# Modulation blocks spread over the tiles of the first projection, with the first norm merged into the setup

## The chip, the cores and the metric

The kernel runs on one core of one Trainium2 chip. The metric is the device time of one execution in microseconds (us), as a median of several runs. The engines are named as the profile names them: PE is TensorE (PEld its weight loads), DVE is VectorE, ACT is ScalarE, POOL is GpSimd, SP is SyncE. SPq and PEq stand for the sequencers of SP and PE, "bank" for a PSUM bank.

## What is computed

Four transformer-like layers on 256 tokens (and 256 context tokens in the first two layers) of width 1024, all in float32. The change touches only the start of the first block: the modulation vectors of two layers, the first norm, and the first input projection.

```python
for layer in range(DEPTH):                      # DEPTH = 2
    mod_l = (silu(c) @ w_ada[layer] + b_ada[layer])[:, None, :]
    mod_c = silu(c_ctx) @ w_ada[layer] + b_ada[layer]
    sh1_l, sc1_l, g1_l, sh2_l, sc2_l, g2_l = split(mod_l, 6, axis=-1)   # c likewise
    h_l = modulate(x_l, sh1_l, sc1_l)           # rms_norm(x) * (1 + scale) + shift
    h_c = modulate(x_c, sh1_c, sc1_c)
    y_l, y_c = even_mixer(h_l, h_c, ...)        # layer 0; layer 1: odd_mixer
    x_l = x_l + g1_l * y_l
    x_l = x_l + g2_l * conv_ffn(modulate(x_l, sh2_l, sc2_l), ...)
```

`w_ada` is 1024 x 6144 per layer, 48 MB of float32 for both. Only `sh1` and `sc1` of layer 0 (a third of layer 0's columns, a sixth of all) are needed by the first norm; the other parts are first read after the even mixer.

## The kernel before

The program is a row of stages. Each stage is one block: within it the engines run their own instruction lists and meet by semaphores, and at its end all engines meet at a barrier. The start of the program, in order:

1. `setup_stage` (L1791). SP loads the parameters, the constants, a table for a later layer ("early") and x, and the first five chunks of `w_ada`. All compute engines wait for the four first loads together (`setup_dma.at(64)`). POOL writes a small bias table (`rpb_rows`) to DRAM and waits for it at the end of the stage, and also stores `dist_rows`, which is wanted many stages later.
2. `modulation_stage(m, 0)` and `modulation_stage(m, 1)` (L1862). `w_ada` comes in 48 chunks of 1 MB (24 blocks of 512 output columns, two chunks each), through a ring of five slots in `work`. For a block PE runs eight matmuls (L1899) with the 128x32 silu of c as stationary operand; four column groups of 32 of the array take turns, so that a block lands in one PSUM bank. ACT copies the bank (L1909), and PE adds up the four groups and turns the row into columns with four small matmuls (L1888, "fold"), one block behind. The bias is added by DVE once per layer (L1928). POOL loads the neighbourhood bias in 32 small DMAs in stage 0, and DVE masks it in stage 1 (L1924). SP starts the loads of the first three weight chunks of the projection at the end of stage 1.
3. `norm_stage` (L308): ACT squares, PE sums, ACT root, DVE reciprocal, then DVE scales (L346) and ACT shifts (L330) in 16 halves.
4. `even_mixer` (L1989) begins with `project_stage` (L361) on 16 tiles of 128 features x 512 tokens. PE's list for its turn i is: the product of tile i (16 matmul records of L1950), the sums of squares of tile i-1 (L404), and for tiles 8 to 15 the rotation of tile i-3 (L412). ACT squares tile i and takes the root of tile i-1 (L423, L430). DVE's turn i is: reciprocal and scaling of tile i (L441, L448), then the three rotary operations of tile i-2 (L460, L463, L465). DVE's turn i-1 can start only when the sums of tile i-1 are there, that is after the product of tile i. Weights come through `ring`, three slots of 1 MB, two tiles per chunk, refilled by SP as products end.
5. `product_stage` (L259) makes the values, and attention follows.

PSUM in `project_stage`: banks 0 to 2 hold products, 3 and 4 sums, 5 and 6 rotations.

## Time and profile before

| | us |
|---|---|
| median of 3 runs | 2585.78 |
| lowest, highest | 2576.2, 2588.4 |
| the profiled execution, its own time | 2580.33 |
| its span on the profile's time axis | 2578.5 |
| mean granted PE clock over the span | 0.906 |
| first matmul of the first modulation stage | 30.16 |
| first matmul of the norm | 190.21 |
| first matmul of the projection | 212.27 |
| first matmul of the product stage after it | 353.59 |

Times of rows are counted from the start of the span. An idle time stands in brackets before a row, with what ended it.
### The profile page before, as it was taken

What the parts mean: (1) busy time and instruction counts of PE and PEld (TensorE: products, weight loads), DVE (VectorE), ACT (ScalarE), POOL (GpSimd) and SP (SyncE); (2) the same over time, 40 slices, a digit from 0 to 9 for tenths busy, and PEclk for the clock granted to TensorE, in tenths of its full rate; (3) what the DMA queues carried; (4) which work ended last, traced back from release to release, by engine and by line L of the source; (5) the groups of instructions that cost most, each with busy time, mean ns of one, the idle gap of its engine ahead of it and who ended that gap; (6) DMA issues with size and microseconds to landing.
All of it is one profiled execution on the core that took longest, in us unless ns stands there. A gap on an engine that the chain in (4) does not pass through costs nothing. (4 is left out here: it accounts for less than half of the span.)

```text
span 2578.5 us, 30737 instructions
## 1 busy us (share of the span) xinstructions
PE 2230.3 (86%) x11838; PEld 1747.9 (68%) x11838; DVE 1303.8 (51%) x1920; ACT 939.5 (36%) x1456; POOL 23.8 (1%) x42
## 2 busy tenths in 40 slices
PE   2788978797999996967899876979998889999998
PEld 0233434666888874735799762769997767878886
DVE  0004534436534525334675418346646548888886
ACT  0012103624323312121554211534434336667674
POOL 3000000000000000000000000000000000000000
PEclk8568989998999997978999987589999979999999
DMA  9990111012322321302355240015543338888885
GB/s 285 318 393 33 65 48 51 1 65 82 115 75 96 123 82 49 115 9 89 131 179 199 96 151 0 17 66 178 197 163 132 131 114 303 301 307 308 295 302 187
DMA packets 53078, 377.25 MB, mean 146 GB/s; under 512 B 6448, under 2 KB 9520, under 8 KB 11248
## 3 DMA queue, kind: packets, MB, share of 16 engines
q1 hardware_dynamic: 48272, 367.71, 39.7%
q0 software_dynamic: 2624, 6.04, 1.1%
q10 hardware_dynamic: 2080, 2.10, 0.3%
q8 instruction: 69, 1.13, 0.2%
q14 instruction: 33, 0.27, 0.0%
HBM read 370.84 MB, written 4.98 MB: 146 GB/s over the span
## 5 line engine op out<-in xcount | busy, mean ns | idle before, releaser
L1681 DVE TENSOR_TENSOR own_w_low<-ring,own_w_high 128x1024 fp32r<-128x1024 f32 (+1 forms) x240 | 308.8, 1327 | 51.0 <-ACT own_w_high L1613 50.6
L1613 ACT ACTIVATE own_w_high<-ring 128x1024 fp32r<-128x1024 f32 (+1 forms) x240 | 261.3, 1138 | 98.6 <-DMA ring<-in_down 42.8
L1950 PE MATMUL bank<-h_act,ring 128*128 128x256 f32 (+1 forms) x784 | 243.3, 469 | 34.8 <-PEq L314 23.2
L1950 PEld LDWEIGHTS bank<-h_act,ring 128*128 128x128 f32 x784 | 153.0, 196 | 118.8 <-issue 104.5
L721 PE MATMUL bank<-h_high_ffn,w_high_ffn 128*128 128x256 f32 x704 | 201.0, 285 | 19.1 <-DVE h_low_ffn L871 19.1
L722 PE MATMUL bank<-h_low_ffn,w_high_ffn 128*128 128x256 f32 x704 | 200.6, 285 | 0.0
L723 PE MATMUL bank<-h_high_ffn,w_low_ffn 128*128 128x256 f32 x704 | 200.5, 285 | 0.0
L714 DVE TENSOR_TENSOR w_low_ffn<-ring,w_high_ffn 128x1024 fp32r<-128x1024 f32 (+1 forms) x120 | 159.2, 1328 | 79.7 <-ACT w_high_ffn L711 79.7
L711 ACT ACTIVATE w_high_ffn<-ring 128x1024 fp32r<-128x1024 f32 (+1 forms) x120 | 136.8, 1142 | 153.0 <-PE bank L723 147.2
L441 DVE RECIPROCAL scr<-scr 128x512 f32<-128x512 f32 (+3 forms) x39 | 108.4, 2781 | 120.6 <-ACT scr L430 120.6
L721 PE MATMUL bank<-h_high_wide,w_high_wide 128*128 128x512 f32 x352 | 137.9, 392 | 14.6 <-DVE h_low_wide L1053 14.6
L721 PEld LDWEIGHTS bank<-h_high_ffn,w_high_ffn 128*128 128x128 f32 x704 | 136.7, 194 | 19.8 <-DVE w_low_ffn L714 19.8
L1481 PE MATMUL bank<-own_w_high,own_x_high 128*128 128x512 f32 (+1 forms) x384 | 147.5, 384 | 0.0
L1483 PE MATMUL bank<-own_w_low,own_x_high 128*128 128x512 f32 (+1 forms) x384 | 143.1, 373 | 0.0
L1482 PE MATMUL bank<-own_w_high,own_x_low 128*128 128x512 f32 (+1 forms) x384 | 143.0, 372 | 0.0
L723 PE MATMUL bank<-h_high_wide,w_low_wide 128*128 128x512 f32 x352 | 137.7, 391 | 0.0
L722 PE MATMUL bank<-h_low_wide,w_high_wide 128*128 128x512 f32 x352 | 137.7, 391 | 0.0
L722 PEld LDWEIGHTS bank<-h_low_ffn,w_high_ffn 128*128 128x128 f32 x704 | 136.7, 194 | 0.0
L723 PEld LDWEIGHTS bank<-h_high_ffn,w_low_ffn 128*128 128x128 f32 x704 | 136.6, 194 | 0.0
L1899 PE MATMUL bank<-work,vals 128*32 128x512 f32 x384 | 77.7, 923 | 60.1 <-DMA work<-in_ada 46.6
L711 ACT ACTIVATE w_high_wide<-ring 128x1024 fp32r<-128x1024 f32 (+1 forms) x60 | 68.5, 1143 | 134.2 <-PE bank L723 133.9
L721 PE MATMUL bank<-y_high_ffn,w_high_ffn 128*128 128x256 f32 x352 | 99.6, 283 | 0.0
(322 smaller groups left out, 4541.1 us busy)
## 6 DMA issues: line engine op xcount, KB each, us to landing
ring<-in_up SPq DMA_DIRECT2D x132, 1024.0 KB, 4.9
ring<-in_down SPq DMA_DIRECT2D x48, 1408.0 KB, 6.2
work<-in_ada SPq DMA_DIRECT2D x48, 1024.0 KB, 10.1
ring<-in_in_e SPq DMA_DIRECT2D x12, 1024.0 KB, 4.9
ring<-in_in_c SPq DMA_DIRECT2D x12, 1024.0 KB, 4.8
ring<-in_up0a SPq DMA_DIRECT2D x11, 1024.0 KB, 4.8
ring<-in_up0b SPq DMA_DIRECT2D x11, 1024.0 KB, 5.0
ring<-in_in_o SPq DMA_DIRECT2D x10, 1024.0 KB, 4.8
```

Of the source, the lines that this page charges most:

```text
L441: m.vstep.step(dve, dve.reciprocal(rstd[0:r, b, 0:w], root[0:r, b, 0:w]))
L711: return act.activation(self.w_high[:, u % UNITS, 0:self.width], self.raw(u), ACT.Copy)
L714: return dve.tensor_tensor(self.w_low[:, u % UNITS, 0:self.width], self.raw(u), self.w_high[:, u % UNITS, 0:self.width].bitcast(F32), ALU. ...
L721: pe.matmul(out, self.w_high[:, b, w], high, start=start, stop=False)
L722: pe.matmul(out, self.w_high[:, b, w], low, start=False, stop=False)
L723: return pe.matmul(out, self.w_low[:, b, w], high, start=False, stop=stop)
L1481: pe.matmul(out, high, w_high, start=start, stop=False)
L1482: pe.matmul(out, low, w_high, start=False, stop=False)
L1483: return pe.matmul(out, high, w_low, start=False, stop=stop)
L1613: act.activation(s.w_high[:, c % BUFFERS, a * w:(a + 1) * w], m.slot(c)[:, a * w:(a + 1) * w], ACT.Copy)\
L1681: dve.tensor_tensor(s.w_low[:, c % BUFFERS, a * w:(a + 1) * w], m.slot(c)[:, a * w:(a + 1) * w], s.w_high[:, c % BUFFERS, a * w:(a + 1) * ...
L1950: last = pe.matmul(bank[:, 0:tokens], w[:, j * P:(j + 1) * P], m.h[:, j, 0:tokens], start=(j == 0), stop=(j == KT - 1))
```

## The change

`setup_stage`, both `modulation_stage`s and the first `norm_stage` become one `first_stage`. It loads parameters, x, constants and four blocks (eight chunks) of `w_ada` in this order, then "early", three projection chunks and two more blocks. Each load has a semaphore of its own, so that ACT and PE start the norm as soon as x and the constants are there. The norm now scales x by the reciprocal root alone, and gain and shift are applied at the end, the token half by ACT and the context half by DVE, when blocks 0 to 3 are folded and added. `dist_rows` is stored as before, but after the rest; the wait for `rpb_rows` and the 32 bias loads move to POOL's list in `project_stage`, behind waits for both stores, and the mask moves to the head of the product stage.

The other 20 blocks run in `project_stage`. `during[i]` names the blocks of turn i: block i+4 for turns 0 to 17, and blocks 22 and 23 in turn 18. At the end of its turn PE folds the block before (`ada_fold`) and multiplies the new one (`ada_rows`); ACT copies at the end of its turn (`ada_copy`); DVE adds (`ada_add`) the block of the turn before at the end of its own turn. All folds write one bank (7), all rows one bank (6), so rotations of up to 256 columns share bank 5, and one rotation waits for DVE to be done with the one before. Blocks 4 and up go through four slots, two blocks, refilled by SP.

```diff
-def project_stage(m, tiles, frees, ones, inv_width, clear=()):
+def project_stage(m, tiles, frees, ones, inv_width, clear=(), ada=(), aside=None):
...
+    rope_bank = lambda q, w: (m.bank[5][:, q % 2 * TOK:q % 2 * TOK + w] if w <= TOK else m.bank[5 + q % 2][:, 0:w])
+    row_bank, fold_bank = m.bank[6], m.bank[7]
+    during = [[b for b in ada if min(b - ada[0], n + 2) == i] for i in range(n + 3)]
...
+                for i in range(n + 3):
+                    if i + 1 in frees:
+                        m.refill_one(sp, frees.index(i + 1), m.product_ready, i + 1)
+                    for b in during[i]:
+                        refill_ada(m, sp, b)
...
+            if aside:
+                aside(m, pool)
...
-                    if q >= 2:
+                    w = t["turn"][3]
+                    if w <= TOK and q >= 1:
+                        pe.wait_ge(*m.rope_done.at(q))
+                    elif q >= 2:
                         pe.wait_ge(*m.rope_done.at(q - 1))
-                    w = t["turn"][3]
-                    pe.matmul(m.bank[5 + q % 2][0:t["rows"], 0:w], t["turn"][0], t["normed"][:, 0:w],
+                    pe.matmul(rope_bank(q, w)[0:t["rows"], :], t["turn"][0], t["normed"][:, 0:w],
                               start=True, stop=True).then_inc(m.rope_ready.sem, 1)
+                for b in during[i]:
+                    if b > ada[0]:
+                        ada_fold(m, pe, b - 1, fold_bank)
+                    ada_rows(m, pe, b, row_bank)
+            if ada:
+                ada_fold(m, pe, ada[-1], fold_bank)
...
+                for b in during[i]:
+                    ada_copy(m, act, b, row_bank)
+            for b in during[n + 1] + during[n + 2]:
+                ada_copy(m, act, b, row_bank)
...
+                for b in during[i - 1] if i else ():
+                    ada_add(m, dve, b, fold_bank)
+            for b in during[n + 2]:
+                ada_add(m, dve, b, fold_bank)
...
+def load_ada(m, sp, b):
+
+    for c in (2 * b, 2 * b + 1):
+        sp.dma_start(ada_slot(m, c), m.dram["ada"][c]).then_inc(ada_landing(m, c)[0], 16)
+
+
+def refill_ada(m, sp, b):
+
+    if b + 2 < ADA_BLOCKS:
+        sp.wait_ge(*m.row_ready.at(b + 1))
+        load_ada(m, sp, b + 2)
+
+
+def ada_rows(m, pe, b, bank):
+
+    for k in range(KT):
+        c = 2 * b + k // 4
+        if k % 4 == 0:
+            pe.wait_ge(*ada_landing(m, c))
+        q = 32 * (k % 4)
+        last = pe.matmul(bank[q:q + 32, :], m.silu[:, k, :], ada_slot(m, c)[:, k % 4 * 512:(k % 4 + 1) * 512],
+                         start=(k < 4), stop=(k >= 4))
+    last.then_inc(m.row_ready.sem, 1)
+
+
+def ada_copy(m, act, b, bank):
+
+    act.wait_ge(*m.row_ready.at(b + 1))
+    if b >= 2:
+        act.wait_ge(*m.mod_folded.at(b - 1))
+    act.activation(m.rows[:, b % 2, :], bank[:, :], ACT.Copy).then_inc(m.row_copied.sem, 1)
+
+
+def ada_fold(m, pe, b, bank):
+
+    pe.wait_ge(*m.row_copied.at(b + 1))
+    if b:
+        pe.wait_ge(*m.mod_ready.at(b))
+    for q in range(4):
+        at = 8 * b + 2 * q
+        last = pe.matmul(bank[:, at:at + 2], m.rows[:, b % 2, q * P:(q + 1) * P], m.c("fold"), start=True, stop=True)
+    last.then_inc(m.mod_folded.sem, 1)
+
+
+def ada_add(m, dve, b, bank):
+
+    dve.wait_ge(*m.mod_folded.at(b + 1))
+    one = 1.0 if b % 12 in (2, 3, 8, 9) else 0.0
+    dve.scalar_tensor_tensor(out=m.mod[:, 4 * b:4 * b + 4, :],
+                             in0=bank[:, 8 * b:8 * b + 8].rearrange("p (i s) -> p i s", s=2), scalar=one,
+                             in1=m.p("b_ada", 4 * b, 4).unsqueeze(2).to_broadcast([P, 4, 2]),
+                             op0=ALU.add, op1=ALU.add).then_inc(m.mod_ready.sem, 1)
+
+
+def first_stage(m, gain, shift):
...
-            sp.dma_start(m.par[:, :], m.dram["par"]).then_inc(m.setup_dma.sem, 16)
-            sp.dma_start(m.con[:, :], m.dram["con"]).then_inc(m.setup_dma.sem, 16)
-            sp.dma_start(early, m.dram["early"]).then_inc(m.setup_dma.sem, 16)
-            sp.dma_start(m.x[:, :, :].rearrange("p k t -> p (k t)"), m.dram["x"]).then_inc(m.setup_dma.sem, 16)
-            for g in range(ADA_RING):
-                load_ada(m, sp, g)
+            sp.dma_start(m.par[:, :], m.dram["par"]).then_inc(m.par_landed.sem, 16)
+            sp.dma_start(m.x[:, :, :].rearrange("p k t -> p (k t)"), m.dram["x"]).then_inc(m.x_landed.sem, 16)
+            sp.dma_start(m.con[:, :], m.dram["con"]).then_inc(m.con_landed.sem, 16)
+            for b in range(ADA_FIRST):
+                load_ada(m, sp, b)
+            sp.dma_start(early, m.dram["early"]).then_inc(m.early_landed.sem, 16)
+            for g in range(RING):
+                m.load_chunk(sp, g)
+            for b in range(2, ADA_FIRST):
+                refill_ada(m, sp, b)
...
+            for b in range(ADA_FIRST):
+                ada_copy(m, act, b, m.bank[b])
+            act.wait_ge(*m.mod_ready.at(ADA_FIRST))
+            for k in range(KT):
+                act.wait_ge(*m.norm_scaled.at(k + 1))
+                hk = m.h[:, k, 0:TOK]
+                act.activation(hk, hk, ACT.Identity, bias=shift(k, 0), scale=gain(k, 0)).then_inc(m.h_ready.sem, 1)
             act.wait_ge(*m.setup_pe.at(2))
-            act.activation(m.small[:, 38:40], m.bank[6][:, 0:2], ACT.Exp).then_inc(m.silu_c.sem, 1)
+            act.activation(m.small[:, 38:40], m.bank[6][:, 0:2], ACT.Exp).then_inc(m.lam_ready.sem, 1)
...
+            pe.wait_ge(*m.con_landed.at(16))
+            for k in range(KT):
+                pe.wait_ge(*m.norm_square.at(k + 1))
+                pe.matmul(norm_bank[:, :], m.c("ones"), sq[:, k % 2, :],
+                          start=(k == 0), stop=(k == KT - 1)).then_inc(m.norm_sum.sem, 1)
+            pe.wait_ge(*m.setup_dve.at(1))
+            pe.matmul(m.bank[6][:, 0:2], m.c("ones", rows=64), lam, start=True, stop=True)
+            pe.wait_ge(*m.silu_c.at(1))
+            for b in range(ADA_FIRST):
+                ada_rows(m, pe, b, m.bank[b])
+                if b >= 1:
+                    ada_fold(m, pe, b - 1, fold_bank)
+            ada_fold(m, pe, ADA_FIRST - 1, fold_bank)
+            pe.wait_ge(*m.early_landed.at(16))
             pe.matmul(m.bank[7][0:8, :], m.p("relb", rows=32), early[0:32, 0:512], start=True, stop=True)\
-              .then_inc(m.setup_pe.sem, 1)
-            pe.wait_ge(*m.setup_dve.at(1))
-            pe.matmul(m.bank[6][:, 0:2], m.c("ones", rows=64), lam, start=True, stop=True).then_inc(m.setup_pe.sem, 1)
+              .then_inc(m.setup_pe.sem, 2)
...
+            dve.wait_ge(*m.norm_root.at(1))
+            m.vstep.step(dve, dve.reciprocal(rstd, root))
+            for k in range(KT):
+                dve.tensor_tensor(m.h[:, k, :], m.x[:, k, :], rstd, ALU.mult).then_inc(m.norm_scaled.sem, 1)
+            for b in range(ADA_FIRST):
+                ada_add(m, dve, b, fold_bank)
+            dve.wait_ge(*m.mod_ready.at(ADA_FIRST))
+            dve.wait_ge(*m.norm_scaled.at(KT))
+            for k in range(KT):
+                hk = m.h[:, k, TOK:TT]
+                dve.tensor_scalar(hk, hk, gain(k, 1), shift(k, 1), ALU.mult, ALU.add)
+            dve.wait_ge(*m.setup_pe.at(2))
...
+                  ada=range(ADA_FIRST, ADA_BLOCKS), aside=load_neighbour_bias)
...
-        setup_stage(m)
-        modulation_stage(m, 0)
-        modulation_stage(m, 1)
-        norm_stage(m, TT, column(0, 1), column(0, 0))
+        m.open_modulation()
+        first_stage(m, column(0, 1), column(0, 0))
```

PE's list in the projection, from the product of tile 2 (bank0 holds the product, bank3 and bank4 the sums, bank6 the rows of a modulation block, bank7 the folds). Before:

```order
L1950 MATMUL bank0<-h_act,ring 128x512 [waits tile_normed]
L1950 MATMUL bank0<-h_act,ring 128x512 x7
L404 MATMUL bank3<-scr0,con 128x512 [waits root_ready,squares_ready]
L1950 MATMUL bank1<-h_act,ring 128x512 [waits tile_normed,chunk_landed2]
L1950 MATMUL bank1<-h_act,ring 128x512 x7
L404 MATMUL bank4<-scr0,con 128x512 [waits root_ready,squares_ready]
```

The same place now, up to the product of tile 3:

```order
L2050 MATMUL bank0<-h_act,ring 128x512 [waits tile_normed]
L2050 MATMUL bank0<-h_act,ring 128x512 x7
L439 MATMUL bank3<-scr0,con 128x512 [waits root_ready,squares_ready]
L1895 MATMUL bank7<-con,ada_rows 128x2 [waits mod_ready,row_copied]
L1895 MATMUL bank7<-con,ada_rows 128x2 x3
L1875 MATMUL bank6<-ada_more,silu_c_rows 32x512 [waits ada_landed6]
L1875 MATMUL bank6<-ada_more,silu_c_rows 32x512 x3
L1875 MATMUL bank6<-ada_more,silu_c_rows 32x512 [waits ada_landed7]
L1875 MATMUL bank6<-ada_more,silu_c_rows 32x512 x3
L2050 MATMUL bank1<-h_act,ring 128x512 [waits tile_normed,chunk_landed2]
```

Between the sums of tile 1 and the product of tile 3 now stand a fold (of block 5) that waits for `mod_ready` and `row_copied`, and the rows of block 6.

DVE's list at the same place, the turns of tiles 1 to 3 (L441 is the reciprocal, L448 the scaling of the product). Before:

```order
L441 RECIPROCAL scr0<-scr0 128x512 [waits root_ready]
L448 SCALAR_TENSOR_TENSOR work0<-bank1,par,scr0 128x512 [waits vector_step]
L441 RECIPROCAL scr0<-scr0 128x512 [waits root_ready]
L448 SCALAR_TENSOR_TENSOR work0<-bank2,par,scr0 128x512 [waits vector_step]
L441 RECIPROCAL scr0<-scr0 128x512 [waits root_ready]
L448 SCALAR_TENSOR_TENSOR work0<-bank0,par,scr0 128x512 [waits vector_step]
```

Now:

```order
L488 RECIPROCAL scr0<-scr0 128x512 [waits root_ready]
L495 SCALAR_TENSOR_TENSOR work0<-bank1,par,scr0 128x512 [waits vector_step]
L1903 SCALAR_TENSOR_TENSOR mod<-bank7,par 128x8 [waits mod_folded]
L488 RECIPROCAL scr0<-scr0 128x512 [waits root_ready]
L495 SCALAR_TENSOR_TENSOR work0<-bank2,par,scr0 128x512 [waits vector_step]
L1903 SCALAR_TENSOR_TENSOR mod<-bank7,par 128x8 [waits mod_folded]
L488 RECIPROCAL scr0<-scr0 128x512 [waits root_ready]
L495 SCALAR_TENSOR_TENSOR work0<-bank0,par,scr0 128x512 [waits vector_step]
```

The addition of a block (L1903) stands behind the reciprocal and the scaling of a tile. The first of these rows adds block 4, in the turn of tile 1.

SP's list at the start of the program. Before:

```order
L1800 DMA par<-in_par 128x1108
L1801 DMA con<-in_con 128x2797
L1802 DMA vals<-in_early 128x1024
L1803 DMA x_resid<-in_x 128x4096
L1858 DMA work<-in_ada 128x2048 x5
```

Now:

```order
L1923 DMA par<-in_par 128x1108
L1924 DMA x_resid<-in_x 128x4096
L1925 DMA con<-in_con 128x2797
L1858 DMA work<-in_ada 128x2048 x6
L1858 DMA ada_more<-in_ada 128x2048 x2
L1928 DMA vals<-in_early 128x1024
L260 DMA ring<-in_in_e 128x2048 x3
```

Eight chunks of `w_ada` are issued at once instead of five, without a barrier behind them, and the projection's first chunks follow them.

## Rows read from the trace of the kernel before

**Rows 1.** The page's groups: busy us, mean ns, idle before and what ended most.

```profile
L1899 PE MATMUL bank<-work,vals 128*32 128x512 f32 x384 | 77.7, 923 | 60.1 <-DMA work<-in_ada 46.6
```

**Rows 2.** DMA issues of the first 40 us: size of one, us from issue to landing.

```profile
work<-in_ada SPq DMA_DIRECT2D x8, 1024.0 KB, 26.0
x_resid<-in_x SPq DMA_DIRECT2D x1, 2048.0 KB, 13.1
...
rpb_rows<-vals POOLq DMA_DIRECT2D x1, 1792.0 KB, 22.8
con<-in_con SPq DMA_DIRECT2D x1, 1398.5 KB, 6.7
...
par<-in_par SPq DMA_DIRECT2D x1, 554.0 KB, 3.7
```

**Rows 3.** Busy time by stretch; last three numbers: granted clock, DMA share, GB/s.

```profile
2.40:30.00 27.60, 2.39 (x4) 0.60 (x4) 1.94 (x10) 1.84 (x4) 2.82 (x2) 1.00 1.01 397
30.00:58.00 28.00, 8.56 (x48) 2.74 (x48) 0.00 (x0) 1.20 (x2) 19.52 (x32) 0.73 0.91 217
```

**Rows 4.** Timeline (start, us) of modulation blocks, at either clock.

```profile
98.85 1.87 PE L1888 MATMUL bank<-con,scr 128*128 128x2 f32 x8
...
100.66 1.94 PE L1899 MATMUL bank<-work,vals 128*32 128x512 f32 x8
...
111.04 1.06 PE L1888 MATMUL bank<-con,scr 128*128 128x2 f32 x8
...
112.03 1.06 PE L1899 MATMUL bank<-work,vals 128*32 128x512 f32 x8
```

**Rows 5.** Timeline of the norm's end and the projection's start.

```profile
199.50 1.28 ACT L323 ACT_TABLE_LOAD   x1
...
205.43 6.49 ACT L330 ACTIVATE h_act<-h_act,mod 128x256 f32<-128x256 f32 x16 [3.94 <-DVE h_act L346]
212.27 16.26 PE L1950 MATMUL bank<-h_act,ring 128*128 128x512 f32 x32 [11.61 <-PEq L314]
```

**Rows 6.** Timeline of one unrotated turn of the projection.

```profile
244.68 7.03 PE L1950 MATMUL bank<-h_act,ring 128*128 128x512 f32 x16
...
251.54 1.02 PE L404 MATMUL bank<-scr,con 128*128 128x512 f32 x2
```

**Rows 7.** Timeline of one rotated turn: from the sums to DVE's last operation.

```profile
305.62 1.02 PE L404 MATMUL bank<-scr,con 128*128 128x512 f32 x2
...
306.68 0.69 ACT L430 ACTIVATE scr<-bank,con 128x512 f32<-128x512 f32 x1 [0.26 <-PE bank L404]
...
307.40 3.35 DVE L441 RECIPROCAL scr<-scr 128x512 f32<-128x512 f32 x1 [3.58 <-ACT scr L430]
310.79 0.75 DVE L448 SCALAR_TENSOR_TENSOR work<-bank,par,scr 128x512 f32<-128x512 f32 x1
...
312.24 0.42 DVE L465 TENSOR_TENSOR work<-work,scr 128x256 f32<-128x256 f32 x1
```

**Rows 8.** Timeline of PE after idle times of 4 to 5 us.

```profile
345.43 1.19 PE L412 MATMUL bank<-work,con 128*128 128x256 f32 x2 [4.44 <-DVE work L465]
...
353.59 29.32 PE L1964 MATMUL bank<-ring,h_act 128*128 128x512 f32 x64 [1.79 <-PEq L378]
...
387.91 12.48 PE L1964 MATMUL bank<-ring,h_act 128*128 128x512 f32 x25 [5.00 <-DMA ring<-in_in_e]
...
1158.65 3.79 PE L2217 MATMUL bank<-con,work 128*128 128x128 f32 x16 [5.28 <-DVE work L2237]
```

**Rows 9.** Stretches as in rows 3, around these places and in the low stretch.

```profile
43.00:111.00 68.00, 35.44 (x152) 13.45 (x152) 0.00 (x0) 3.58 (x6) 7.08 (x12) 0.50 0.85 257
216.90:343.10 126.20, 124.09 (x295) 55.74 (x294) 64.89 (x41) 20.55 (x32) 0.00 (x0) 1.00 0.19 67
343.20:356.80 13.60, 5.59 (x8) 2.51 (x9) 9.39 (x16) 0.00 (x0) 0.00 (x0) 0.50 0.00 0
...
387.90:390.90 3.00, 2.99 (x4) 1.45 (x5) 0.00 (x0) 0.00 (x0) 0.00 (x0) 0.50 0.56 235
```

More of the change, by code:

```diff
@@ L38 @@
 RING = 3
-ADA_RING = 5
+ADA_BLOCKS = 24
+ADA_FIRST = 4
+ADA_SLOTS = 8
 SLOT = 22 * P
@@ L171, in __init__ @@
         self.h_ready = signal("h_ready")
-        self.setup_dma = signal("setup_dma")
+        self.par_landed = signal("par_landed")
+        self.con_landed = signal("con_landed")
+        self.x_landed = signal("x_landed")
+        self.early_landed = signal("early_landed")
+        self.silu_cleared = signal("silu_cleared")
+        self.lam_ready = signal("lam_ready")
+        self.mod_folded = signal("mod_folded")
+        self.mod_ready = signal("mod_ready")
         self.table_ready = signal("table_ready")
@@ L203, in __init__ @@
         self.landed = [signal(f"chunk_landed{i}") for i in range(RING)]
-        self.ada_landed = [signal(f"ada_landed{i}") for i in range(ADA_RING)]
+        self.ada_landed = [signal(f"ada_landed{i}") for i in range(ADA_SLOTS)]
         self.vstep = Chain(stack.enter_context(nc.semaphore("vector_step")))
@@ L221, in open_scratch, with open_modulation @@
         self.scr = sb("scr", 12 * TT)
+    def open_modulation(self):
+        self.more = self.scratch.enter_context(self.nc.sbuf_tensor("ada_more", [P, 2 * 2048], F32))
+        self.rows = self.scratch.enter_context(self.nc.sbuf_tensor("ada_rows", [P, 2, 512], F32))
     def close_scratch(self):
@@ L245, in load_chunk, with refill_one @@
         sp.dma_start(self.ring[:, g % RING, 0:w], self.dram[name][i]).then_inc(self.landed[g % RING].sem, 16)
+    def refill_one(self, sp, k, signal, value):
+        if self.chunk + k + RING < len(self.order):
+            sp.wait_ge(*signal.at(value))
+            self.load_chunk(sp, self.chunk + k + RING)
     def refill(self, sp, frees):
@@ L287, in _ @@
         def _(dve):
+            if prelude:
+                prelude(m, dve)
             for i, (_, _, engine, take) in enumerate(items):
@@ L381, in _ @@
         def _(sp):
-            m.refill(sp, [(m.product_ready, k) for k in frees])
+            if not ada:
+                m.refill(sp, [(m.product_ready, k) for k in frees])
+            else:
+                for i in range(n + 3):
[3 more added lines that the diff above has]
+                        refill_ada(m, sp, b)
         @block.gpsimd
         def _(pool):
+            if aside:
+                aside(m, pool)
             for i, ap in enumerate(clear):
@@ L459, in _ @@
                     wide = lambda ap: ap[0:r, :].unsqueeze(1).to_broadcast([r, g, TOK])
-                    dve.tensor_tensor(three(side[0:r, q % 2, 0:w]), three(m.bank[5 + q % 2][0:r, 0:w]),
+                    dve.tensor_tensor(three(side[0:r, q % 2, 0:w]), three(rope_bank(q, w)[0:r, :]),
                                       wide(sin), ALU.mult)
@@ L1784, in route_stage, with ada_slot, ada_landing @@
     m.tok_norm.advance(1)
-def setup_stage(m):
+def ada_slot(m, c):
+    if c < 4:
+        return m.work[:, c * 2048:(c + 1) * 2048]
+    i = c % 4
+    return m.work[:, (4 + i) * 2048:(5 + i) * 2048] if i < 2 else m.more[:, (i - 2) * 2048:(i - 1) * 2048]
+def ada_landing(m, c):
+    return (m.ada_landed[c].sem, 16) if c < 4 else (m.ada_landed[4 + c % 4].sem, 16 * (c // 4))
+def load_ada(m, sp, b):
[35 more added lines that the diff above has]
+def first_stage(m, gain, shift):
     nc = m.nc
@@ L1795, in setup_stage @@
     lam = m.small[0:64, 36:38]
+    sq = m.scr[:, 0:2 * TT].rearrange("p (b t) -> p b t", b=2)
+    root, rstd = m.scr[:, 2 * TT:3 * TT], m.scr[:, 3 * TT:4 * TT]
+    fold_bank, norm_bank = m.bank[4], m.bank[5]
     with nc.Block(no_gpsimd_drain=True) as block:
@@ new lines, in _ @@
+            act.activation(m.silu[:, :, 0:2], m.p("c").rearrange("p (k s) -> p k s", k=KT), ACT.Silu)\
+               .then_inc(m.silu_c.sem, 1)
+            act.wait_ge(*m.x_landed.at(16))
+            for k in range(KT):
+                if k >= 2:
+                    act.wait_ge(*m.norm_sum.at(k - 1))
+                act.activation(sq[:, k % 2, :], m.x[:, k, :], ACT.Square).then_inc(m.norm_square.sem, 1)
+            act.wait_ge(*m.con_landed.at(16))
+            act.wait_ge(*m.norm_sum.at(KT))
@@ new lines, in _ @@
+            act.activation(root, norm_bank[:, :], ACT.Sqrt, bias=m.c("eps"), scale=1.0 / D).then_inc(m.norm_root.sem, 1)
+            for b in range(ADA_FIRST):
[5 more added lines that the diff above has]
+                act.activation(hk, hk, ACT.Identity, bias=shift(k, 0), scale=gain(k, 0)).then_inc(m.h_ready.sem, 1)
@@ new lines, in first_stage, with load_neighbour_bias @@
+    m.norm_square.advance(KT)
+    m.norm_sum.advance(KT)
+    m.norm_root.advance(1)
+    m.norm_scaled.advance(KT)
+    m.h_ready.advance(KT)
+def load_neighbour_bias(m, pool):
+    na = m.bias[:, :].rearrange("p (h t r c) -> p h t r c", h=8, t=2, r=4)
+    pool.wait_ge(*m.rpb_stored.at(16))
+    pool.wait_ge(*m.table_stored.at(16))
+    for load in range(32):
+        t, par, h = load // 16, load // 8 % 2, load % 8
+        pool.dma_start(na[64 * par:64 * par + 64, h, t, :, :],
+                       bass.AP(m.rpb_rows, h * 896 + (3 - 2 * t - par) * P + 63,
+                               [[56 * P - 1, 64], [P, 4], [1, GRID_W]])).then_inc(m.bias_loaded.sem, 16)
@@ L1945, in feature_tile, with mask_neighbour_bias @@
+def mask_neighbour_bias(m, dve):
+    dve.wait_ge(*m.bias_loaded.at(512))
+    rows = m.bias[:, :].rearrange("p (g c) -> p g c", c=GRID_W)
+    m.vstep.step(dve, dve.tensor_tensor(rows, rows, m.c("namask").unsqueeze(1).to_broadcast([P, 64, GRID_W]), ALU.add))
 def feature_tile(m, k, tokens):
```

95 lines of the change are left out of this document (10 added, 85 removed).

## The prediction

> **What bounds the kernel now.** I read the page first, then the timeline of the first 400 us, the DMA issues, and the busy time by stretch. Before the projection the kernel fetches 48 MB of `w_ada`, and PE mostly waits for it: the modulation's matmuls are busy for 77.7 us, and PE stood idle for 60.1 us before them, 46.6 us of it for `work<-in_ada` [rows 1]. The projection begins at 212.27 us [rows 5]. From there to the product stage at 353.59 us [rows 8], 141.3 us, PE is the bound: 124.1 us busy in 126.2 at a granted clock of 1.00 [rows 9], the eight products of a tile taking 7.03 us and its sums 1.02 [rows 6]. Meanwhile the DMA share is 0.19 [rows 9]. So a wait for transfers stands beside a stretch in which the transfers have room and PE has none. What counts is PE's own list there, and what its new rows wait for.
>
> **What comes earlier.** The head of the program, up to the first product, is bound by DMA now. To be landed before block 3 can be multiplied: 554 + 2048 + 1398.5 + 8 x 1024 = 12192.5 KB, and beside it the `rpb_rows` store of 1792 KB [rows 2]; together 14.32 MB. From 2.4 to 30 us the queues moved 397 GB/s [rows 3], store included: 36.1 us, so the last chunk lands at 38.5 us. The norm hides under it: squares and sums (PE has the constants at about 13 us), root, reciprocal and scaling would, by the durations of the old norm, be through by about 35 us. Behind the last chunk, at the lower clock, since PE mostly waited: its four matmuls 1.94, fold of block 2 1.87, the addition and handovers 0.4, fold of block 3 1.87 [rows 4], addition 0.3, eight shifts by 6.49 / 16 = 0.41, so 3.25, a table load 1.28 [rows 5], the exponential and its two DVE operations 0.5, handovers 0.6, barrier 0.35. Sum 12.4. The projection starts at 51 us, **161 us earlier**. Bounds: at 415 GB/s or 370 GB/s the landing moves by 3 us, and full clock in the folds takes off 3: 156 to 165 us.
>
> **What the projection gets.** At full clock a fold costs 0.98 us from its start to that of the rows (111.04 to 112.03), and the two chunks of a block about 1.9 [rows 4]: 2.9 us for each of 20 blocks on the engine that is the bound, 58 us. The 20 copies on ACT and 20 additions on DVE fit between their tiles. The loads need 2 MB of `w_ada` and half a chunk of weights per turn, 2.6 MB, and get at least the 217 GB/s which all queues had in the worst stretch, while the POOL stores ran [rows 3]: 12 us, less than a turn will turn out to take.
>
> **The wait that the order brings.** In PE's turn i the fold of block i+3 waits for `mod_ready` at i+3, that is for the addition of block i+2. DVE makes that addition at the end of its own turn i-1, behind the reciprocal and the scaling of tile i-1. And these can't begin before PE's sums of tile i-1, which stand in PE's turn i, directly ahead of the fold. So from turn 2 on PE issues the sums and then stands still until the whole chain is through: root, reciprocal, scaling, rotation, addition. Counted from the start of the sums at 305.62, the scaling ends at 311.54, 5.9 us later; with a rotation the last operation ends at 312.66, 7.0 later [rows 7]. Plus addition and handover 0.2 to 0.3: the fold starts 6.15 or 7.3 us behind the start of the sums, of which PE is busy for 1.02 (with a rotation 1.45). **Stall 5.1 us** in turns 2 to 10, 5.85 in turns 11 to 16: 46 + 35 = 81 us, and 3 us in turns 17 and 18, where only rotation and addition stand ahead. 84 us together. Before, PE filled exactly this time with the product of the next tile: 6.86 us from the start of the product to that of the sums [rows 6]. Queued behind the fold are the rows of the next block, the next product, and by it ACT and DVE; nobody gets ahead.
>
> The tail gives something back: before, PE idled 4.44 us [rows 8] and some 4 us more for DVE there, and the last blocks fill that, 8.4 us. A last copy, fold and addition add 2. At full clock the projection then takes 141.3 + 58 + 84 - 8.4 + 2 = 277 us.
>
> **The clock.** It won't stay full. After 4.44 us idle the rotation of two records took 1.19 us, at a clock of 0.50; after 5.00 us idle (387.91) the clock was 0.50 for the next 3.0 us, and the product stage after the tail again began at 0.50 until 356.8 [rows 8, 9]. So each of some 17 stalls gives the next work half speed: first the fold (1.87 in place of 0.98) and rows (1.94 a chunk in place of 1.06 [rows 4]), then part of the product. Folds and rows alone don't bring the clock back quickly: from 43 to 111 us, with PE busy for 35 us of 68, it stayed at 0.50 [rows 9]. The work behind an idle time stayed at half speed for 3.0 us (387.9 to 390.9), 3.2 (353.59 to 356.8) and 4.6 (212.27 to 216.9) [rows 5, 8, 9]. I take the fold's 1.9 us and then 3.0 to 4.6 us, 4.9 to 6.5 in all, which costs half of itself, 2.5 to 3.3. As folds stand between the stall and the product, I take the upper end: 17 x 3.3 = 56 us. Projection 333 us, **192 us longer** than before. Bounds 0 (the clock stays) and 4 us a turn: 277 to 345 us.
>
> The Trainium skill would price this lower: its page "TensorE: Matmul & The Clock Gate", section "The HAM clock gate (the "warmup" mystery)", says to model the ramp penalty as under 1% of a typical kernel's span. By that the term is at most 25.8 us in place of 56, and the sum 2580 us, no change. The 1.19 us rotation after 4.44 us of idle [rows 8] is what speaks for counting it turn by turn; the rule is the third rival below.
>
> **The sum.** Span 2578.5 - 161 + 192 = 2609.5, plus the 1.8 us that the profiled execution has around its span: 2611 against its own 2580.3. The median shown is 5.5 us above that execution, so the median would be at 2611 to 2617; I take 2614. What follows the projection is unchanged: the mask on DVE stands ahead of its first move there, and PE's first product covers it.
>
> **Rivals.**
> 1. The clock comes back while the rows run, or just behind them. Then a turn costs 2.3 us, not 3.3: projection 277 + 40 = 317, 2594 to 2600. For it: the fold at 111.04 and the rows behind it did run at full clock in the modulation [rows 4]. Against: the low stretch [rows 9]. 13%.
> 2. The clock stays full over stalls of 5.1 us. Then 277: 2578.5 - 161 + 135.7 + 1.8 = **2555**, the other side. It decides when the clock costs less than 1.5 us a turn. For: each stall lies between some 10 us of work without a gap. Against: three idle times of 4.4 to 5.3 us in rows 8, the two whose clock the stretches show both at 0.50. 6%.
> 3. The ramp costs at most 26 us in all: 2580. 6%.
> 4. The fold doesn't wait (I misjudge which addition it needs): 141.3 + 58 - 8.4 + 2 = 193, so 2470. The order of DVE's list, with the addition of block 4 behind the reciprocal of tile 1, speaks against. 3%.
> 5. The loads come late: while `dist_rows` is stored, now at about 48 us and on, a turn waits for `work<-in_ada` on top. At 217 GB/s [rows 3] and 6.3 MB due in the first three turns, some 10 to 20 us: 2630. 6%.
>
> The forecast itself: 66%. Faster than 2573 has rivals 2 and 4 and a little more, 0.12; within 0.5% (2573 to 2599), about what a measurement of this kernel can tell from no change, rival 3, most of rival 1 and the low edge of the forecast, 0.14; slower 0.74. The range takes the forecast with its bounds for start and clock and nearly all of rival 1: 2588 to 2632.
>
> **What would show it.** The first product at 48 to 54 us. In each turn from 2 on an idle time of PE of about 5 us (5.9 with rotations) before the fold's matmuls, ended by DVE's addition to `mod`; turns of 19 to 21 us in place of 7.7 and 8.2; fold groups of 1.87 us; a clock that falls and rises once a turn, mean 0.7 or so in the projection. Projection 325 to 340 us. If PE isn't idle before the folds, step "the wait" is wrong; if it is, but folds take 1.06, the clock step is; if the idle time ends with `work<-in_ada`, rival 5 holds. If the first product is later than 56 us, the head is mis-sized.

## The result and the profile after

The changed kernel takes 2631.45 us (median of 4 runs, 2626.59 to 2634.36), the kernel before in the same session 2587.09: a ratio of **1.0178 (1.0145 to 1.0211)**, slower by 46 us (44 by the medians). The profiled execution took 2630.81 us against 2580.33 before, 50.5 us more. The forecast said 2614, a median 28 us above that of before, and 31 us more for the profiled execution.

The page, sections 1, 2 and 5 of after (busy time; tenths in 40 slices; groups):

```profile
span 2629.0 us, 30759 instructions
...
PE 2266.6 (86%) x11838; PEld 1767.5 (67%) x11838; DVE 1306.1 (50%) x1938; ACT 938.3 (36%) x1449; POOL 23.9 (1%) x42
...
PEclk8787769988999998877999987579999979999999
...
L1895 PE MATMUL bank<-con,ada_rows 128*128 128x2 f32 x192 | 39.9, 330 | 85.6 <-DVE mod L1903 84.2
```

The folds now have 85.6 us of idle time before them, 84.2 of it for DVE's additions to `mod`. Where PE stood idle for 60.1 us before the modulation's rows [rows 1], it now waits for `w_ada` once, for 1.8 us, between 50 and 420 us. The start, by the timeline of after:

```profile
13.07 9.39 PE L1976 MATMUL bank<-scr,con 128*128 128x512 f32 x16 [13.07 <-DMA con<-in_con]
...
37.38 3.64 PE L1875 MATMUL bank<-ada_more,silu_c_rows 128*32 128x512 f32 x16
...
42.37 1.02 PE L1895 MATMUL bank<-con,ada_rows 128*128 128x2 f32 x8 [0.35 <-DVE mod L1903]
...
50.13 9.36 PE L2050 MATMUL bank<-h_act,ring 128*128 128x512 f32 x16 [5.78 <-PEq L1919]
...
90.42 1.94 PE L1875 MATMUL bank<-work,silu_c_rows 128*32 128x512 f32 x8 [1.78 <-DMA work<-in_ada]
```

The last chunk of block 3 ends PE's rows at 41 us, and the first product stands at 50.13 in place of 212.27 [rows 5]. One unrotated turn of the projection (to be held against [rows 6]), and the middle of a rotated one (against [rows 7]):

```profile
139.03 1.02 PE L439 MATMUL bank<-scr,con 128*128 128x512 f32 x2
...
140.80 3.35 DVE L488 RECIPROCAL scr<-scr 128x512 f32<-128x512 f32 x1 [15.32 <-ACT scr L473]
144.19 0.75 DVE L495 SCALAR_TENSOR_TENSOR work<-bank,par,scr 128x512 f32<-128x512 f32 x1
144.86 0.15 DVE L1903 SCALAR_TENSOR_TENSOR mod<-bank,par 128x8 f32<-128x8 f32 x1
...
145.16 1.84 PE L1895 MATMUL bank<-con,ada_rows 128*128 128x2 f32 x8 [5.12 <-DVE mod L1903]
146.93 3.55 PE L1875 MATMUL bank<-ada_more,silu_c_rows 128*32 128x512 f32 x16
...
150.41 7.13 PE L2050 MATMUL bank<-h_act,ring 128*128 128x512 f32 x16
...
157.38 1.02 PE L439 MATMUL bank<-scr,con 128*128 128x512 f32 x2
...
300.08 1.84 PE L1895 MATMUL bank<-con,ada_rows 128*128 128x2 f32 x8 [5.81 <-DVE mod L1903]
301.85 3.64 PE L1875 MATMUL bank<-ada_more,silu_c_rows 128*32 128x512 f32 x16
305.42 8.04 PE L2050 MATMUL bank<-h_act,ring 128*128 128x512 f32 x16
```

PE ends the sums and then idles 5.12 us while DVE makes the reciprocal (3.35), the scaling (0.75) and, last, the addition of 0.15 us for which the fold waits. Fold and rows then take 1.84 and 3.55 us, the durations of the lower clock [rows 4]. The product here was back at 7.13 us. The unrotated turns alternate: in every second one the product took 7.13 to 7.28, in the others, as in all rotated turns, it was still slow at its start and took 8.03 to 8.78. The waits of after between 50 and 420 us (in total, times, longest), and the stretch of the projection (columns as in [rows 3]):

```profile
PE bank L1895 <- DVE mod L1903: 83.9, 17, 5.8
...
POOL bias L2029 <- DMA dist_rows<-vals: 47.9, 1, 47.9
```

```profile
50.00:384.00 334.00, 246.08 (x785) 106.71 (x785) 76.48 (x77) 33.77 (x53) 19.63 (x32) 0.76 0.49 159
```

A mean of 0.76 between the levels 1.00 and 0.50 means 0.48 of 334 us at the lower one, 160 us.

**Where the time stands.** The same instruction in both traces, in us from the start:

| place | before | after | after minus before |
|---|---|---|---|
| first product of the projection | 212.27 | 50.13 | -162.1 |
| product stage behind it | 353.59 | 383.98 | +30.4 |
| narrow matmuls of a later mixer, start | 1484.4 | 1520.2 | +35.8 |
| the same, end | 1510.0 | 1550.8 | +40.8 |
| a later attention stage, start | 1636.2 | 1679.2 | +43.0 |
| the same, end | 1700.0 | 1751.7 | +51.7 |
| end of the span | 2578.5 | 2629.0 | +50.5 |

Up to the product stage the forecast's +31 is +30.4. The other 20.1 us come behind it, in stages that the prediction called unchanged.

### The profile page after: what moved, and what is told of

Same layout as the page of the kernel before. It is cut to its first block and busy times, and to the rows that moved or that the text cites. A ratio compares the mean times of both kernels' runs of the same rounds, so it can differ in the third digit from the quotient of the medians.

```text
span 2629.0 us, 30759 instructions
## 1 busy us (share of the span) xinstructions
PE 2266.6 (86%) x11838; PEld 1767.5 (67%) x11838; DVE 1306.1 (50%) x1938; ACT 938.3 (36%) x1449; POOL 23.9 (1%) x42
## 5 line engine op out<-in xcount | busy, mean ns | idle before, releaser
L2050 PE MATMUL bank<-h_act,ring 128*128 128x256 f32 (+1 forms) x784 | 256.0, 486 | 29.3 <-PEq L337 11.6
L1895 PE MATMUL bank<-con,ada_rows 128*128 128x2 f32 x192 | 39.9, 330 | 85.6 <-DVE mod L1903 84.2
L1895 PEld LDWEIGHTS bank<-con,ada_rows 128*128 128x128 f32 x192 | 38.5, 297 | 104.4 <-issue 99.5
```

Source lines behind the costliest of these rows:

```text
L2050: last = pe.matmul(bank[:, 0:tokens], w[:, j * P:(j + 1) * P], m.h[:, j, 0:tokens], start=(j == 0), stop=(j == KT - 1))
```

## The experiments

### The order of DVE's list: `add_first`

Only the place of the addition changes:

```
             for i in range(n + 3):
+                for b in during[i - 1] if i else ():
+                    ada_add(m, dve, b, fold_bank)
                 if i < n:
...
-                for b in during[i - 1] if i else ():
-                    ada_add(m, dve, b, fold_bank)
```

> The changed kernel with one thing moved: DVE makes the addition of a modulation block at the head of its turn, ahead of the reciprocal of the tile, and no longer behind it. Same work, same waits on PE. Theory A (order): PE's fold waits only because the addition stands behind a chain that starts with PE's own sums. Then the 84 us of idle time before the folds go, and with them the falls of the clock, 50 to 56 us: the projection takes 193 to 200 us in place of 334, the whole kernel 2490 to 2500 us, about 3.5% under the kernel before. Rival B (load): folds and four-column rows between the tiles hold the clock low by themselves. Then only the idle time goes: projection near 250, kernel near 2548. Rival C (DVE is too full): the fold waits for something else on DVE, the projection stays above 300 us.

Measured: 2513.87 us (2510.5 to 2517.7), ratio 0.9702 (0.9672 to 0.9732). Two lines turn 1.8% slower into 3.0% faster: the wait was the order of the list and nothing in the data. But the projection took 216.0 us, more than the 193 to 200 that I gave it, and the kernel lies above its range too. Timeline and stretch of this kernel:

```profile
80.24 0.95 PE L1895 MATMUL bank<-con,ada_rows 128*128 128x2 f32 x8
84.32 1.94 PE L1875 MATMUL bank<-work,silu_c_rows 128*32 128x512 f32 x8 [3.13 <-DMA work<-in_ada]
90.86 1.94 PE L1875 MATMUL bank<-work,silu_c_rows 128*32 128x512 f32 x8 [4.60 <-DMA work<-in_ada]
...
129.91 1.93 PE L1875 MATMUL bank<-ada_more,silu_c_rows 128*32 128x512 f32 x8 [3.77 <-DMA ada_more<-in_ada]
```

```profile
50.00:267.00 217.00, 198.39 (x785) 89.08 (x786) 76.81 (x78) 33.80 (x53) 19.52 (x32) 0.92 0.76 244
```

The fold follows the sums at once and takes 0.95 us. Now the next resource shows: the faster turns want more bytes per microsecond, and PE waits for `w_ada` while POOL's store and loads run. That is what rival 5 said of the changed kernel, where it cost only one wait of 1.8 us.

### What the clock costs: `fill`

The wait stays; PE runs eleven matmuls in it, whose results nothing uses, into a product bank that is free by then:

```
+                if ada and 2 <= i <= n:
+                    pe.wait_ge(*m.tile_normed.at(i - 1))
+                    for _ in range(11):
+                        pe.matmul(m.bank[(i + 1) % 3][:, 0:TOK], m.c("ones"), m.h[:, 0, 0:TOK], start=True, stop=True)
```

> The changed kernel with eleven matmuls of 128 x 256 (0.43 us each at full clock, 4.7 us) added in turns 2 to 16 between sums and fold; their results are used by nobody. PE is busy while it would have waited for DVE. Theory A: the clock no longer falls, so the added work makes the kernel faster: turns of 16.0 and 17.2 us in place of 19.3 and 20.5, projection 280 to 287 us in place of 334, kernel about 2580 us. It measures the clock's part of the loss alone, since the wait for DVE stays. Rival B (folds and rows hold the clock low): the fillers run at half speed too, 9.4 us, longer than the wait: projection above 400 us. Rival D (the clock costs little): no change, 2625 to 2640.

Measured: 2577.8 us (2570.93 to 2590.0), ratio 0.9954 (0.9935 to 0.9973). A turn, and the stretch of the projection:

```profile
98.83 1.02 PE L439 MATMUL bank<-scr,con 128*128 128x512 f32 x2
99.69 4.91 PE L454 MATMUL bank<-h_act,con 128*128 128x256 f32 x22
104.97 1.02 PE L1899 MATMUL bank<-con,ada_rows 128*128 128x2 f32 x8 [0.37 <-DVE mod L1907]
105.92 1.93 PE L1879 MATMUL bank<-ada_more,silu_c_rows 128*32 128x512 f32 x16
107.77 7.13 PE L2054 MATMUL bank<-h_act,ring 128*128 128x512 f32 x16
114.75 1.02 PE L439 MATMUL bank<-scr,con 128*128 128x512 f32 x2
```

```profile
50.00:334.00 284.00, 266.69 (x1114) 148.60 (x1112) 76.27 (x76) 33.79 (x53) 19.52 (x32) 0.97 0.58 187
```

The fold starts 6.14 us behind the sums, as it did in after (145.16 - 139.03 = 6.13): the wait is untouched. But in this turn everything behind it runs at full clock, and the projection takes 285.4 us in place of 333.9. By starts of the sums, the eight unrotated turns from 98.83 to 226.16 take 15.92 us each; in after, those from 100.91 to 251.85 take 18.87. The rotated ones take 17.04 in place of 20.48. So the lower clock costs 2.95 and 3.44 us a turn, 48.4 us in all. That is a lower bound: a mean of 0.97 still leaves some 17 of the 284 us at the lower level, behind the late loads of turn 2 and in the tail. Work added without use made the kernel 54 us faster by the medians. The profiled executions differ by 58.6 us: 48.4 in the projection, 9.2 in the stages behind it, where the clock differs too, and 1.0 ahead of it.

This also settles the third rival. The Trainium skill ("TensorE: Matmul & The Clock Gate", section "The HAM clock gate (the "warmup" mystery)") has the ramp penalty under 1% of a typical kernel's span. Here one stage pays 48.4 us, 1.8% of 2629, so the trace doesn't agree where that is used, as in the rival, for a stall that comes once a tile.

### The shared bank of the rotations: `ropes`, `both`, `before_shared`

The changed kernel gives banks 6 and 7 to rows and folds, and rotations of up to 256 columns share bank 5, in stages without blocks too. My prediction passed over this. `ropes` is the changed kernel with both banks back in the stages without blocks:

```
-    rope_bank = lambda q, w: (m.bank[5][:, q % 2 * TOK:q % 2 * TOK + w] if w <= TOK else m.bank[5 + q % 2][:, 0:w])
+    rope_bank = lambda q, w: (m.bank[5][:, q % 2 * TOK:q % 2 * TOK + w] if ada else m.bank[5 + q % 2][:, 0:w])
...
-                    if w <= TOK and q >= 1:
+                    if ada and q >= 1:
                         pe.wait_ge(*m.rope_done.at(q))
```

> The changed kernel with one part undone: in the stages without modulation blocks a rotation alternates again between banks 5 and 6 and waits for the last but one. In the first projection nothing differs. Theory E: the 18 to 20 us that the changed kernel loses behind its product stage come from the shared bank, directly (2.6 us in the tail of the second projection, some more in the later ones) and through the clock: 2610 to 2622 us, and 15 us or more between the two kernels' later parts go. Rival F: the later loss is the luck of the clock in stages that stand at its edge, and only the direct waits, 3 to 6 us, go: 2624 to 2630.

Measured: 2629.75 us (2626.6 to 2639.8), ratio 1.0158 (1.0132 to 1.0184), whose interval overlaps that of the changed kernel. The traces are finer than the medians: what follows the first projection takes 2241.4 us in place of 2245.0. Where it comes from is seen at the end of a later projection, in the timeline of after and then of before:

```profile
1057.49 1.19 PE L449 MATMUL bank<-work,con 128*128 128x256 f32 x2 [3.98 <-DVE work L512]
1060.08 1.19 PE L449 MATMUL bank<-work,con 128*128 128x256 f32 x2 [1.40 <-DVE work L512]
1062.91 1.41 PE L2064 MATMUL bank<-ring,h_act 128*128 128x128 f32 x5 [1.64 <-PEq L404]
```

```profile
1025.21 1.19 PE L412 MATMUL bank<-work,con 128*128 128x256 f32 x2 [3.98 <-DVE work L465]
1028.04 2.26 PE L1964 MATMUL bank<-ring,h_act 128*128 128x128 f32 x9 [1.64 <-PEq L378]
```

With one bank the last rotation waits for DVE's last operation on the one before; with two it doesn't, and the stage ends 2.6 us sooner (5.42 against 2.83 us from the first of these rows to the product).

`both` joins `ropes` and `add_first`:

> Additions first, and rotations on banks of their own in the stages without blocks. Theory A and E: 2475 to 2485 us. A with rival F: 2485 to 2497. It is the version that should beat both kernels.

Measured: 2511.68 us (2507.4 to 2514.07), ratio 0.9699 (0.9669 to 0.9728): above both ranges that I gave it, since the projection again took longer (215.4 us), and 2 us from `add_first`, inside the spread of either. `before_shared` puts the shared bank of the changed kernel, its choice by width and its wait, into the kernel before, and nothing else:

```
+    rope_bank = lambda q, w: (m.bank[5][:, q % 2 * TOK:q % 2 * TOK + w] if w <= TOK else m.bank[5 + q % 2][:, 0:w])
...
+                    if w <= TOK and q >= 1:
+                        pe.wait_ge(*m.rope_done.at(q))
```

> The kernel before with one part of the change: rotations of up to 256 columns share bank 5 and wait for the one before. Theory J: this costs 1.5 to 2.6 us directly in the tail of each projection but the first, where the DVE chain covers most, 4 to 7 us in all: ratio 1.0015 to 1.003. Rival F: nothing measurable, under 1 us. If the ratio is above 1.005 the shared bank also moves the clock of the later stages.

Measured: 2589.85 us (2582.54 to 2602.07), ratio 1.0012 (0.9995 to 1.0029). By medians the effect is 3 us with an interval from -1 to +8: not told from zero. By the trace its first projection took 143.9 us in place of 141.3, and it stands 4.2 us further behind before at the narrow matmuls that follow below. So the shared bank is real and small, 3.6 to 4.2 us behind the product stage, and leaves some 16 of the 20 us open.

### The head without the overlap: `head_alone`

The new first stage, but blocks 4 to 23 in a stage of their own between it and the projection, which is then as before:

```
+def rest_stage(m):
...
+            for b in rest:
+                ada_rows(m, pe, b, rows[b % 2])
+                if b > ADA_FIRST:
+                    ada_fold(m, pe, b - 1, folds)
...
         first_stage(m, column(0, 1), column(0, 0))
+        rest_stage(m)
         even_mixer(m)
```

> One part of the change alone: the new first stage as it is, but blocks 4 to 23 in a stage of their own between it and the projection (same rows, copies, folds and additions, two row banks), and the projection without any block. Theory A: the stage is bound by the loads, 40 MB behind the 18 MB of the head at about 400 GB/s, or by rows and fold at the lower clock, 5.5 us a block: the projection starts at 158 to 170 us and takes 141 us as before, kernel 2540 to 2560 us. The difference to the kernel before, 35 to 50 us, is what merging setup and norm into the loads is worth; the rest of the gain of the earlier start was only bought by putting blocks between the tiles. Rival G: the head is what pays and spreading the blocks gives nothing: as fast as the kernel with the additions first, 2514 us or less.

Measured: 2569.59 us (2560.23 to 2579.78), ratio 0.9933 (0.9913 to 0.9952). The projection starts at 187.4 us, and the kernel ends, later than I gave it. Its waits and its stretch from 50 us:

```profile
PE bank L1875 <- DMA work<-in_ada: 30.4, 11, 11.1
```

```profile
50.00:187.00 137.00, 94.69 (x480) 36.82 (x480) 3.29 (x20) 11.95 (x20) 0.00 (x0) 0.61 0.86 309
```

Alone the 20 blocks mostly wait for their loads: 30.4 us for these and 17.2 for those to `ada_more`, at a DMA share of 0.86 and 309 GB/s. PE is busy for 94.7 of the 137 us at a mean clock of 0.61, so the lower clock has a share that no run separates. The new head is worth 25 us (212.3 - 187.4) at the start of the projection, and 18.7 us of the kernel's median. At 2569.59 against 2513.87 of `add_first`, spreading the blocks does pay. The rest of the 162 us is not saved work but work moved to where transfers have room, and it is won only if PE's list has no new wait there.

### The loads and stores under the projection: `spread`

`both`, with POOL's transfers moved apart from the first turns:

```
     pool.wait_ge(*m.rpb_stored.at(16))
-    pool.wait_ge(*m.table_stored.at(16))
+    pool.wait_ge(*m.product_ready.at(4))
...
+    pool.wait_ge(*m.product_ready.at(10))
+    pool.dma_start(m.dist_rows.ap().rearrange("c h j -> h c j"), table.unsqueeze(1).to_broadcast([8, P, 512]))\
```

> Additions first and own rotation banks, and POOL's transfers moved: the 32 bias loads wait for the product of tile 4 and the store of dist_rows for the bias loads and the product of tile 10. With the additions first the projection took 216 us, not 193 to 200, with PE waiting for w_ada in turns 2, 5 and a few more. Theory H: the two POOL transfers run back to back at the start of the projection and take the bandwidth that the blocks need; spaced out, the double buffer absorbs them: projection 200 to 207 us, kernel 2495 to 2503 us. Rival I: they cost the same wherever they stand, since a turn of 10.8 us needs 2.6 MB anyway: 2508 to 2515 us.

Measured: **2502.47 us** (2498.33 to 2506.49), ratio 0.9682 (0.9654 to 0.9711), the best of those timed in several runs. The projection takes 208.0 us in place of 215.4. A turn:

```profile
98.22 1.02 PE L439 MATMUL bank<-scr,con 128*128 128x512 f32 x2
99.08 0.95 PE L1895 MATMUL bank<-con,ada_rows 128*128 128x2 f32 x8
99.96 1.92 PE L1875 MATMUL bank<-work,silu_c_rows 128*32 128x512 f32 x16
101.81 7.13 PE L2053 MATMUL bank<-h_act,ring 128*128 128x512 f32 x16
108.78 1.02 PE L439 MATMUL bank<-scr,con 128*128 128x512 f32 x2
```

10.56 us from sums to sums is PE's work and nothing else: 7.73 before, and 2.83 for a block, where the prediction's price was 2.9. Over the whole projection PE still waits 7.9 us for loads to `ada_more`, in two waits.

### The rest behind the projection: `before_again`, `pad1`, `pad4`

What took the other 16 us? Two stages run at another clock, though their instructions are the same. The stretches of the narrow matmuls and of the attention stage, first of before, then of after, of `before_shared` and of `pad1` (busy time by engine, granted clock third from the end):

```profile
1484.40:1510.00 25.60, 25.60 (x129) 21.31 (x128) 1.22 (x3) 2.82 (x6) 0.00 (x0) 0.96 0.23 83
1636.20:1700.00 63.80, 59.20 (x305) 49.08 (x305) 22.93 (x101) 30.73 (x108) 0.00 (x0) 0.63 0.00 1
```

```profile
1520.20:1550.80 30.60, 30.60 (x129) 23.89 (x128) 1.23 (x4) 2.81 (x6) 0.00 (x0) 0.80 0.20 69
1679.20:1751.70 72.50, 68.18 (x305) 56.84 (x304) 23.29 (x103) 30.90 (x109) 0.00 (x0) 0.55 0.00 1
```

```profile
1490.80:1516.40 25.60, 25.60 (x129) 21.31 (x128) 1.22 (x3) 2.82 (x6) 0.00 (x0) 0.96 0.23 83
1642.60:1715.40 72.80, 68.52 (x306) 57.18 (x305) 23.09 (x103) 31.05 (x109) 0.00 (x0) 0.55 0.00 1
```

```profile
1392.00:1418.40 26.40, 26.40 (x130) 21.87 (x129) 1.28 (x4) 2.81 (x6) 0.00 (x0) 0.93 0.23 80
1545.00:1611.30 66.30, 61.98 (x306) 51.59 (x306) 23.04 (x101) 30.91 (x109) 0.00 (x0) 0.61 0.00 1
```

The narrow stretch begins after the same idle time in both. Its first row already differs by 1.7 us, and the thin matmuls (128*32 of the array), with no idle time ahead of them, by 2.8 (timelines of before and of after):

```profile
1483.82 11.99 PE L1950 MATMUL bank<-h_act,ring 128*128 128x256 f32 x48 [4.64 <-PEq L378]
...
1499.22 3.64 PE L2305 MATMUL bank<-h_act,ring 128*32 128x256 f32 x16
```

```profile
1519.63 13.65 PE L2050 MATMUL bank<-h_act,ring 128*128 128x256 f32 x48 [4.65 <-PEq L404]
...
1537.23 6.42 PE L2406 MATMUL bank<-h_act,ring 128*32 128x256 f32 x16
```

In before the granted clock was 0.50 up to 1486.6 us and 1.00 behind it. In after it was 0.50 up to 1525.8, and again from 1536.1 to 1542.9, though PE had no idle time ahead of that.

`before_again` is the kernel before without an edit, to see whether its first trace was typical:

> The kernel before, unchanged, for a second profile of it. Its profiled execution took 2580.3 us, and 17 later executions 2581 to 2599. Theory K: the part behind the product stage takes some 2233 to 2240 us in a usual execution and only 2225 in the one profiled first, so 8 to 15 of the 18 us that the changed kernel seems to lose there are the choice of the execution, by the clock in the stages between 1450 and 1700 us. Rival L: 2225 again; then the change does cost 18 us there.

Measured: 2577.15 us in one execution, 2223.5 us behind the first product of the product stage, attention again 63.9. That is rival L and not theory K. Still, 22 other executions of before in that session had a median of 2588.25 (2577.77 to 2594.5), so both profiled ones lie at the low edge. `before_shared`, at 2591.5, has the attention stage at 72.8 us, and `head_alone` has it at 72.5, both without blocks in the projection and with the narrow stretch at 25.6. So the longer attention stage doesn't need the blocks. Whether the kernel before itself reaches 73 us in its slower executions, so that these 9 us of the 20 are the choice of the execution that the prediction started from, is not shown: both of its traces have 64.

`pad1` and `pad4` are `spread` with one or four copies of 128x256 on DVE ahead of a reciprocal in the norm that stands before the narrow matmuls. They add work and shift what follows: the narrow matmuls start 3.7 us (`pad1`) and 2.5 us (`pad4`) later behind the product stage than in `spread`.

```
             dve.wait_ge(*m.norm_root.at(1))
+            for _ in range(pad):
+                m.vstep.step(dve, dve.tensor_copy(sq[:, 0, 0:tokens], root))
```

> The kernel named spread with one copy of 128 x 256 put ahead of the reciprocal in the norm ahead of the third layer's projection, some 0.3 us of added idle time for PE, hundreds of us behind the changed stages. Theory M (edge): the products behind that norm's projection took 26.2 us from a fixed matmul in the four profiles whose first projection held no blocks and 31.2 us in the six that held them, at the same idle time of 4.65 us ahead, only because the clock came back 2.8 or 6.2 us behind it; a slight shift of when the work starts decides this, so this kernel changes that stage by several us with 0.3 us of delay, or not, and the stages behind with it. Rival N (cause in the change): something in the changed code slows that stage itself; then it stays at 31.2 us.

> The same with four copies, some 1.2 us of added idle time. Theory M: the stage takes 26.2, 31.2 or another value, and the attention stage at 1640 to 1700 us of the kernel before takes 64 or 73 us; the part behind the first product stage changes by more than the 1.2 us added, in one direction or the other. Rival N: 31.2 and 73 us, total plus 1.2.

Measured, one execution each: 2488.61 us (`pad1`) and 2501.49 us (`pad4`), beside 2498.33 of the profiled `spread`. In both the narrow stretch took 26.2 to 26.4 us, near before's 25.6, where `spread` and the five other traces with blocks in the projection had 30.6, and attention took about 66 where they had 72.5. `pad1` with more work was 9.8 us shorter behind the projection. `pad4` lost the gain again in the last stages. So the same instructions cost 25.6 to 26.4 or 30.6 us, and 64, 66 or 73, by when the clock steps fall, and against rival N the narrow stretch is short again with blocks in the projection. A shift of the work can do this, as theory M has it; that the shift alone did it in the changed kernel is argued, not shown. How such a step could be foreseen is not settled; two single executions don't say that a copy is a gain.

## Why the prediction was wrong in size and right in kind

- **Head**: 51 us, bounds on the start 156 to 165 us earlier. Measured 50.13, 162.1 earlier. Right, with two terms off that partly cancel: the last two folds ran at full clock (1.02 us for the last in place of 1.87), and ACT's eight shifts took 4.04 us in place of 3.25.
- **Block price** 2.9 us of PE at full clock: right (`spread`, 10.56 against 7.73 us a turn).
- **The wait**: 5.1 and 5.85 us, 84 in all. Measured 5.12 and 5.81, 83.9 in 17 waits. `add_first` shows that it is the order of DVE's list. Right, and it is the cause of the loss: without it the kernel is 3% faster.
- **The clock**: 17 x 3.3 = 56 us. Measured 48.4 in all. Too high by 7.7: eight unrotated turns cost 2.95 each and not 3.3, turn 2, where the loads were late in `fill` too, 0.5, and the tail from the rotation at 359.98 on 4.0 for two stalls of 1.5 us. The rotated turns cost 3.44. Rival 1's picture, the clock back when the rows end, holds in every other unrotated turn and in no rotated one.
- **Full-clock part** 277 us: too low by about 8, as `fill` has 285.4 at 0.97. In `fill` 5.7 us of it are in turn 2 (21.6 us against 15.92), where the loads come late; the tail took about 2 us more. Part of both is the clock, which `fill` doesn't hold at full there. The two errors cancel, so that 333 us for the projection met 333.9. That the sum met is partly luck.
- **The step that failed**: "What follows the projection is unchanged". It is 20.1 us longer: 3.6 us by the shared bank of the rotations (`ropes`), which stood in the diff and for which I set no term; 8.7 us in the attention stage (63.8 and 72.5 us); 5.0 us in the narrow matmuls (25.6 and 30.6), and the remaining 3 spread over the rest, not traced further. The attention and the narrow part are the clock, at 0.63 or 0.55 and 0.96 or 0.80, on the same instructions. What set the clock so there stays open: `before_shared` and `head_alone` have the long attention stage without blocks in the projection, `pad1` and `pad4` the short narrow stretch with them. With the 20 us in the sum, 2611 becomes 2631. By medians the forecast was 17 us short and not 20, since the profiled execution of before lay 5.5 us under its median, 3 of which I had added, and that of after only 0.6 us under its own.
- **The rivals**: rivals 2 (clock stays) and 4 (no wait) are wrong by the rows, 3 by `fill`. Rival 4's 193 us for a projection without the wait is too low as well: `add_first` has 216.0. Rival 5 has its mechanism but not its size: one wait of 1.8 us in after. It became the next bound once the wait was gone.

## What to carry to other kernels

When work is threaded into an engine's list, look up where the small operation that releases it stands in the other engine's list: 0.15 us of DVE queued behind 4.1 us cost 84 us of idle time and 48 us of clock, and moving it ahead gave 4.5%. Before moving work under another stage, ask which stage now has the transfers: they are the next bound. A short idle time on PE can be dearer than its length: here 5.12 us cost 2.95 us more by the clock, once a tile. And a change of banks must be costed in every stage that shares the helper.

## What I had not expected

- Unused matmuls in the idle time made the kernel 54 us faster (`fill`), most of it in fold, rows and the first part of the product.
- The same 129 matmul records after the same 4.64 us of idle time took 25.6 or 30.6 us, and an attention stage 63.8 to 72.8 us, with no difference in their instructions. 22 executions of the kernel before spread over 17 us. A profile of one execution is no exact base: a difference of 10 us between the traces of two kernels can lie wholly in such stages, and the comparison of the same stretch in several traces shows it.
- POOL's wait for its 2 MB store of `dist_rows` was 47.9 us long, and with store and small loads moved away from the first turns the projection was 7.4 us shorter (`spread` against `both`).
